# Scores two items ahead in attention, and W2 one expert tile later with overflow tiles mixed in

**Profiler page.** How to read it: one execution, slowest core, us unless ns; L and a number is a source line. 1 busy time by engine, 2 the same in 40 slices (tenths; PEclk the granted TensorE clock), 3 DMA queues, 4 the chain that set the end, 5 groups by cost and what they waited for, 6 DMA issues and landing times.

```text
span 3605.8 us, 57074 instructions; the slowest of 8 cores (3455.0 to 3605.8 us)
## 1 busy us (share of the span) xinstructions
PE 2678.1 (74%) x20992; PEld 1590.7 (44%) x20992; DVE 1098.4 (30%) x1809; ACT 1685.4 (47%) x2151; POOL 343.8 (10%) x350
## 2 busy tenths in 40 slices
PE   5999994666585888888888888888487654667670
PEld 2555552333232555555555555555233333445450
DVE  4656654544610111111111111111243554222224
ACT  2444443321212777778777777777411111222220
POOL 0000000000000000000000000000000233554540
PEclk9999997787897999999999999999798766888885
DMA  7333327121036232314141414111532203658108
GB/s 230 140 131 141 141 94 186 71 70 47 12 129 128 58 67 58 85 40 89 36 89 36 89 36 89 36 37 36 115 90 94 94 12 139 209 193 262 51 1 279
DMA packets 116170, 355.63 MB, mean 99 GB/s; under 512 B 25450, under 2 KB 63082, under 8 KB 100528
## 3 DMA queue, kind: packets, MB, share of 16 engines
q1 hardware_dynamic: 79200, 258.85, 22.0%
q0 software_dynamic: 36704, 93.12, 12.3%
HBM read 375.44 MB, written 166.94 MB: 150 GB/s over the span
## 4 chain that ended last, share of the span: by engine, by line
PE 52%; ACT 17%; DVE 10%; issue 9%; DMA 7%; another core or an unknown queue 4%; ACTq 1%; DVEq 0%; POOL 0%; SPq 0%; POOLq 0%
ACT pT L878 15%; PE PC L937 9%; PE PC L485 6%; PE PA L915 5%; PE PB L476 3%; PE PA L476 3%; PE PB L915 3%; PE PD L937 2%; PE PA L1542 2%; PE PA L724 2%; PE PA L1549 2%; PE PB L1065 2%; PE PB L802 2%; PE PA L805 2%
## 5 line engine op out<-in xcount | busy, mean ns | idle before, releaser
L937 PE MATMUL PC<-vh,pT 128*128 128x129 bf16 x6272 | 570.9, 221 | 224.1 <-ACT pT L878 194.3
L878 ACT ACTIVATE pT<-PA 128x1024 bf16<-128x1024 f32 (+3 forms) x640 | 573.3, 896 | 178.3 <-PE PA L915 119.0
L937 PEld LDWEIGHTS PC<-vh,pT 128*128 128x128 bf16 x6272 | 386.3, 97 | 602.6 <-issue 590.9
L878 ACT ACTIVATE pT<-PB 128x1024 bf16<-128x1024 f32 (+3 forms) x640 | 573.2, 896 | 124.5 <-PE PB L919 53.1
L887 DVE COPY acc<-PC 128x387 f32<-128x387 f32 x64 | 32.9, 556 | 1273.5 <-PE PD L937 1273.5
L915 PE MATMUL PA<-qh,kh 68*128 68x512 bf16 (+3 forms) x1280 | 345.4, 351 | 30.8 <-DMA kh<-KTs 29.5
L937 PE MATMUL PD<-vh,pT 128*128 128x129 bf16 x2432 | 350.4, 222 | 0.0
L915 PE MATMUL PB<-qh,kh 68*128 68x512 bf16 (+3 forms) x1280 | 345.3, 351 | 0.1
L485 PE MATMUL PC<-wslot,hT 128*128 128x512 bf16 x1024 | 233.7, 382 | 4.6 <-DVE wslot L405 4.6
L937 PEld LDWEIGHTS PD<-vh,pT 128*128 128x128 bf16 x2432 | 191.5, 98 | 3.2
L485 PEld LDWEIGHTS PC<-wslot,hT 128*128 128x128 bf16 x1024 | 100.7, 98 | 127.3 <-issue 8.0
(11 more groups left out here) (226 smaller groups left out, 3667.1 us busy)
## 6 DMA issues: line engine op xcount, KB each, us to landing
ewb<-ewp POOLq DMA_DIRECT2D x32, 1536.0 KB, 10.8
ew<-ewb SPq DMA_DIRECT2D x32, 1536.0 KB
xt<-xf SPq DMA_DIRECT2D x16, 2048.0 KB, 9.9
Vs<-vsb SPq DMA_DIRECT2D x16, 1032.0 KB, 3.9
vh<-Vs SPq DMA_DIRECT2D x8, 2064.0 KB, 27.6
KTs<-ktsb SPq DMA_DIRECT2D x16, 1024.0 KB, 4.8
kh<-KTs SPq DMA_DIRECT2D x16, 1024.0 KB, 19.4
yt<-y2s SPq DMA_DIRECT2D x16, 1024.0 KB, 10.7
```

Source lines behind the costliest of these rows:

```text
L878: act.activation(out=PT[n % NPT][:, :, a0 * 128:512], in_=st[:, :, a0 * 128:512], func=AF.Exp, scale=0.125).then_inc(s_ex, 1)
L937: ins = pe.matmul(AVB[i // 3][:, (i % 3) * 129:(i % 3 + 1) * 129], lhsT=PT[n % NPT][:, c, a * 128:(a + 1) * 128], rhs=VH[h % 2][:, t, kb * ...
```

**Old kernel.**

- median of 3 runs: 3613.67 us (3608.7 to 3619.25)
- profiled execution: time, span of its slowest core: 3606.8 us, 3605.8 us
- cores 0 to 3, spans and clock: 3574.7 to 3605.8 us, 0.896 to 0.899
- cores 4 to 7, spans and clock: 3455.0 to 3484.1 us, 0.904 to 0.913
- PE busy: 2678.1 us (74%)
- ACT busy: 1685.4 us (47%)
- DVE busy, POOL busy: 1098.4 us (30%), 343.8 us (10%)
- chain that ended last: PE, ACT, DVE, issue, DMA: 52%, 17%, 10%, 9%, 7%

**Task.**

```python
def diff_attention(q, k, v, lam, slopes):
    ...
    def block(i):
        ...
        sc = jnp.where((dist >= 0)[None, None, None], sc + alibi[None, :, None], -jnp.inf)
        p = jax.nn.softmax(sc, axis=-1)
        a = p[:, :, 0] - lam * p[:, :, 1]
        return jnp.einsum('bhqk,bhkd->bhqd', a.astype(v.dtype), v)
...
def reference(x, ...):
    h = rmsnorm(x, norm1_g[l])
    proj = h @ w_in[l]
    ...
    x = x + merged @ w_out[l]
    h2 = rmsnorm(x, norm2_g[l])
    # per token: group by softmax, the two best of 8 experts in it, weights e_w normalised
    # y = sum over chosen e of weight * ((silu(h2 @ w1[e]) * (h2 @ w3[e])) @ w2[e])
    x = x + hierarchical_moe(h2, w_rg[l], b_rg[l], w_re[l], b_re[l], w1[l], w3[l], w2[l])
```

**Patch.** In attention TensorE now issues the scores of items 0 and 1, and from then on the scores of item n + 2 ahead of AV of item n. In the expert stage W2 of tile i comes behind W1 and W3 of tile i + 1 and the transposes of tile i + 2, on TensorE and in the copies out. The tiles run in a new order: 20 expert tiles, and then overflow and expert tiles in turn. The first two weight loads are issued ahead of the table read, four gathers are issued at the start, and the overflow places are written from tile 0 on.

```diff
@@ -942,9 +942,10 @@
     def b_pe():
         pe.wait_ge(s_kpos, 64)
         b_qk(0)
+        b_qk(1)
         for n in range(8 * NIT):
-            if n + 1 < 8 * NIT:
-                b_qk(n + 1)
+            if n + 2 < 8 * NIT:
+                b_qk(n + 2)
             b_av(n)
         end_stage(pe, 5)

@@ -1122,6 +1123,8 @@
             if s >= 1:
                 rt_store(s - 1)
         rt_store(3)
+        ew_load(0)
+        ew_load(1)
         sp.wait_ge(s_h2st, 64)
         sp.wait_ge(s_fsc, 16 * 32)
         sp.dma_start(out=tabf[:, 0:2 * NE], in_=tabs.rearrange("(p i) o -> p (i o)", p=128)[:, 0:2 * NE]).then_inc(s_tabf, 16)
@@ -1447,12 +1450,29 @@
     s_c2 = sem("y2_added")
     s_out = sem("out_stored")

+
+
+    NFIRST = 20
+    order = list(range(NFIRST))
+    for i in range(max(NE - NFIRST, OVT)):
+        if i < OVT:
+            order.append(NE + i)
+        if NFIRST + i < NE:
+            order.append(NFIRST + i)
+
+    ew_turn = [sum(1 for j in range(i % NEW, i, NEW) if (order[j] < NE) == (order[i] < NE)) for i in range(NTILE)]
+
+    def ew_load(i):
+        e = order[i]
+        if i >= NEW:
+            sp.wait_ge(s_py, 2 * (i - NEW + 1))
+        sp.dma_start(out=EWT[i % NEW][:], in_=ewb[e * 128:(e + 1) * 128, :]).then_inc(s_ew[i % NEW], 16)
+
     def moe_sp():
-        for e in range(NE):
-            if e >= NEW:
-                sp.wait_ge(s_py, 2 * (e - NEW + 1))
-            sp.dma_start(out=EWT[e % NEW][:], in_=ewb[e * 128:(e + 1) * 128, :]).then_inc(s_ew[e % NEW], 16)
-            if e == 20:
+        for i in range(2, NTILE):
+            if order[i] < NE:
+                ew_load(i)
+            if i == NFIRST:
                 sp.wait_ge(s_osc, 16 * 32)
                 sp.dma_start(out=tabf[:, 2 * NE:NHT], in_=tabs.rearrange("(p i) o -> p (i o)", p=128)[:, 2 * NE:NHT]).then_inc(s_tabo, 16)

@@ -1476,40 +1496,41 @@
     def x_gather(i):
         if i >= 3:
             pool.wait_ge(s_xt6, 2 * (i - 3) + 2)
+        t = order[i]
         for hf in range(2):
             pool.indirect_dma_start(out=XG[i % 3][:, hf, :], out_offset=None, in_=h2s,
-                                    in_offset=bass.IndirectOffsetOnAxis(ap=xidx[:, 2 * i + hf:2 * i + hf + 1], axis=0),
+                                    in_offset=bass.IndirectOffsetOnAxis(ap=xidx[:, 2 * t + hf:2 * t + hf + 1], axis=0),
                                     bounds_check=lim["tokens"], oob_is_err=False).then_inc(s_xg[i % 3], 16)

     def moe_pool():
         pool.wait_ge(s_xz, 3)
         pool.wait_ge(s_fix, 1)
-        for i in range(3):
+        for i in range(4):
             x_gather(i)
         for i in range(NTILE):
-            if i + 3 < NTILE:
-                if i + 3 == NE:
+            if i + 4 < NTILE:
+                if i + 4 == NFIRST:
                     pool.wait_ge(s_oth, 1)
-                x_gather(i + 3)
-
-            if 2 <= i < 18:
-                if i == 2:
+                x_gather(i + 4)
+
+            if i < 16:
+                if i == 0:
                     pool.wait_ge(s_oadr, 1)
-                for j in (2 * (i - 2), 2 * (i - 2) + 1):
+                for j in (2 * i, 2 * i + 1):
                     pool.indirect_dma_start(out=tabs, out_offset=bass.IndirectOffsetOnAxis(ap=oadr[:, j // 16, j % 16:j % 16 + 1], axis=0),
                                             in_=rc[:, 64 + j:65 + j], in_offset=None,
                                             bounds_check=lim["places"], oob_is_err=False).then_inc(s_osc, 16)
             pool.wait_ge(s_ya6, i + 1)
             pool.wait_ge(s_yd6, i + 1)
             for hf in range(2):
-                pool.indirect_dma_start(out=y2s, out_offset=bass.IndirectOffsetOnAxis(ap=yidx[:, 2 * i + hf:2 * i + hf + 1], axis=0),
+                pool.indirect_dma_start(out=y2s, out_offset=bass.IndirectOffsetOnAxis(ap=yidx[:, 2 * order[i] + hf:2 * order[i] + hf + 1], axis=0),
                                         in_=YS[i % 2][:, hf, :], in_offset=None,
                                         bounds_check=lim["answers"], oob_is_err=False).then_inc(s_ysc[i % 2], 16)
             j = i + NEW
-            if NE <= j < NTILE:
+            if j < NTILE and order[j] >= NE:
                 pool.wait_ge(s_py, 2 * i + 2)
                 pool.indirect_dma_start(out=EWT[j % NEW][:], out_offset=None, in_=ewb,
-                                        in_offset=bass.IndirectOffsetOnAxis(ap=eidx[:, j - NE:j - NE + 1], axis=0),
+                                        in_offset=bass.IndirectOffsetOnAxis(ap=eidx[:, order[j] - NE:order[j] - NE + 1], axis=0),
                                         bounds_check=lim["weights"], oob_is_err=False).then_inc(s_eo[j % NEW], 16)

     def moe_tx(i):
@@ -1524,15 +1545,24 @@
             if c % 4 == 3:
                 ins.then_inc(s_xt6, 1)

+    def moe_y(i):
+        w2 = EW2[i % NEW]
+        pe.wait_ge(s_hid, i + 1)
+        for hf in range(2):
+            if i >= 1:
+                pe.wait_ge(s_ya6 if hf == 0 else s_yd6, i)
+            for dh in range(2):
+                for fc in range(2):
+                    ins = pe.matmul((PB2 if hf == 0 else PD2)[dh], lhsT=HID[i % 2][:, fc, hf * 128:(hf + 1) * 128],
+                                    rhs=w2[:, fc, dh * 512:(dh + 1) * 512], start=fc == 0, stop=fc == 1)
+            ins.then_inc(s_py, 1)
+
     def moe_pe():
         moe_tx(0)
         for i in range(NTILE):
-            w13, w2 = EW13[i % NEW], EW2[i % NEW]
+            w13 = EW13[i % NEW]
             xt = XTT[i % 2]
-            if i < NE:
-                pe.wait_ge(s_ew[i % NEW], 16 * (i // NEW + 1))
-            else:
-                pe.wait_ge(s_eo[i % NEW], 16 * ((i - NE) // NEW + 1))
+            pe.wait_ge((s_ew if order[i] < NE else s_eo)[i % NEW], 16 * (ew_turn[i] + 1))
             pe.wait_ge(s_xa, i + 1)
             pe.wait_ge(s_xd, i + 1)
             if i >= 1:
@@ -1551,15 +1581,9 @@
             ins.then_inc(s_pb, 1)
             if i + 1 < NTILE:
                 moe_tx(i + 1)
-            pe.wait_ge(s_hid, i + 1)
-            for hf in range(2):
-                if i >= 1:
-                    pe.wait_ge(s_ya6 if hf == 0 else s_yd6, i)
-                for dh in range(2):
-                    for fc in range(2):
-                        ins = pe.matmul((PB2 if hf == 0 else PD2)[dh], lhsT=HID[i % 2][:, fc, hf * 128:(hf + 1) * 128],
-                                        rhs=w2[:, fc, dh * 512:(dh + 1) * 512], start=fc == 0, stop=fc == 1)
-                ins.then_inc(s_py, 1)
+            if i >= 1:
+                moe_y(i - 1)
+        moe_y(NTILE - 1)

     def moe_xt_act(i):
         act.wait_ge(s_xt6, 2 * i + 1)
@@ -1574,14 +1598,25 @@
             act.activation(out=SA[i % 2][:], in_=PA2[0], func=AF.Silu).then_inc(s_si, 1)
             if i + 1 < NTILE:
                 moe_xt_act(i + 1)
-            act.wait_ge(s_py, 2 * i + 1)
-            if i >= 2:
-                act.wait_ge(s_ysc[i % 2], 32 * (i // 2))
-            act.activation(out=YS[i % 2][:, 0, :], in_=PB[:], func=AF.Copy).then_inc(s_ya6, 1)
+            if i >= 1:
+                moe_y_act(i - 1)
+        moe_y_act(NTILE - 1)
+
+    def moe_y_act(i):
+        act.wait_ge(s_py, 2 * i + 1)
+        if i >= 2:
+            act.wait_ge(s_ysc[i % 2], 32 * (i // 2))
+        act.activation(out=YS[i % 2][:, 0, :], in_=PB[:], func=AF.Copy).then_inc(s_ya6, 1)

     def moe_xt_dve(i):
         dve.wait_ge(s_xt6, 2 * i + 2)
         dve.tensor_copy(out=XTT[i % 2][:, 4:8, :], in_=PXT[:, 4:8, :]).then_inc(s_xd, 1)
+
+    def moe_y_dve(i):
+        dve.wait_ge(s_py, 2 * i + 2)
+        if i >= 2:
+            dve.wait_ge(s_ysc[i % 2], 32 * (i // 2))
+        dve.tensor_copy(out=YS[i % 2][:, 1, :], in_=PD[:]).then_inc(s_yd6, 1)

     def moe_dve():
         for i in range(3):
@@ -1595,13 +1630,12 @@
             dve.tensor_tensor(out=HID[i % 2][:].rearrange("p f t -> p (f t)"), in0=SA[i % 2][:], in1=PA2[1], op=ALU.mult).then_inc(s_hid, 1)
             if i + 1 < NTILE:
                 moe_xt_dve(i + 1)
-            dve.wait_ge(s_py, 2 * i + 2)
-            if i >= 2:
-                dve.wait_ge(s_ysc[i % 2], 32 * (i // 2))
-            dve.tensor_copy(out=YS[i % 2][:, 1, :], in_=PD[:]).then_inc(s_yd6, 1)
-            if i == 22:
+            if i >= 1:
+                moe_y_dve(i - 1)
+            if i == NFIRST - 4:
                 dve.wait_ge(s_tabo, 16)
                 rows_dve(2 * NE, NHT).then_inc(s_oth, 1)
+        moe_y_dve(NTILE - 1)
         for b in range(16):
             dve.wait_ge(s_yt[b % NYT], 16 * (b // NYT + 1))
             dve.scalar_tensor_tensor(out=X1[:, b, :], in0=YT[b % NYT][:, 0, :], scalar=CW[:, 0, b:b + 1], in1=X1[:, b, :],
```

**Effect.** Change in run time: -7.7%.

The kernel after takes 3337.59 us (median of 4 runs) against 3611.18; the ratio is 0.9233 with a 95% interval of 0.9183 to 0.9283, some 274 us faster (executions slowed by a lower granted clock on some of the cores are left out of the ratio). The profiled execution after took 3333.9 us.

The account below looks back on a forecast made before the run. The prediction took the longer of TensorE and ScalarE to set attention's pace once scores are always ready. Sum: 3614 - 147 (attention) - 40 (expert stage) = 3427 us, predicted as 3430 us, range 3365 to 3500 us.

Parts of the forecast that it names:

- scores arriving late held up ScalarE: Attention: scores of item n + 1 stand behind AV of item n - 1, every second exponential comes late; ScalarE idle 40 us in 200.
- the next scores would then always be ready, and the longer of the two engines set the pace: Attention, scores of n + 2 issued once exponential n has ended: a full-width item takes about 1.065 us instead of 1.185.
- TensorE needs 1.02 us an item: Attention: TensorE, where it does not wait, gets from one AV to the next in 1.02 us.
- forecast of -147 us for attention: Attention: 107 us off from 896 full-width items, some 40 more from 384 narrower items.
- ScalarE needs 1.02 us an item as well: Attention: the full-width exponentials themselves need 1.02 us on ScalarE.
- a fuller TensorE would be granted 0.96 of the clock: Attention: TensorE almost as full as ScalarE; where 97% busy its granted clock was 0.96, against 0.98 here.
- The strongest way to slower: Attention: clock of 0.80, 1.275 us an item, attention grows by 81 us, to 3695 us; chance of slower 0.03.
- the expert part gives 40 us: Expert stage, about 500 us and 47 tiles: hidden waits and relieved transfers, less a new stall and later weight buffers, -40 us.
- its wait for the hidden activations: Expert stage: TensorE waits 77 us for the hidden activations, which W2 one tile later hides.
- The stall of 10 us: Expert stage: a new stall of some 10 us when the second table is read closer behind its load.
- unnamed waits there are row and weight transfers, which the mixed tiles relieve: Expert stage: 115 us of unnamed waits of VectorE's product, taken for weight and row transfers, relieved by mixed-in tiles with few rows.

**Why the prediction named the right cause and undersized it.**

**The main cause.** Before the change one tile of scores went a round of 2.37 us in which exponential, AV and the next scores followed each other, and two tiles shared that round: 1.185 us an item. With the scores of item n + 2 issued ahead of AV of item n, the 0.45 us of AV drop out of the round, which is left with 1.17 us from the start of the exponential to the start of the scores and 0.75 from there to the next exponential: 1.91 us, 0.955 an item. For 896 full-width items that is 0.23 x 896 = 206 us, and the starts of the exponentials in the two traces add up to the same 206; the attention stage fell from 1423 to 1172 us, so the 384 narrower items gave the other 45. With the attention part alone the kernel took 3356.7 us, some 255 of the 274 us.

**That scores arriving late held up ScalarE: right.** Its busy time rose from 160 to 189 us in 200. Four kernels show the round. An extra 0.08 us matmul ahead of AV in the kernel before lengthened two items from 2.37 to 2.45 us, though TensorE waited 0.32 us in each round. In the kernel after it cost 0.08 us for two items ahead of the scores (2.00) and about 0.04 ahead of AV (1.95). An exponential 0.05 us shorter gave 0.05 us for two items.

**That the next scores would then always be ready, and the longer of the two engines set the pace: wrong.** The pace of 0.955 us an item lies above what either engine needs (about 0.89 on TensorE and 0.92 on ScalarE, both worked out below). Exponentials start 0.92 and 0.99 us apart in turn, so every second one still comes later than ScalarE could start it. The round of one tile sets the pace, and the forecast had no term for it. By itself that would have made the forecast too fast, by 0.035 us an item or some 31 us, and not too slow.

**That TensorE needs 1.02 us an item: wrong, and this is the step that failed.** The forecast took the distance from one AV to the next in the trace before, 2161.64 to 2162.66, as work, since no wait stood beside the second AV, and built 1.065 us an item on it. But the exponential that this AV needed was running:

```profile
2161.49 1.02 ACT L878 ACTIVATE pT<-PA 128x1024 bf16<-128x1024 f32 x1
```

It ended at 2162.51, and AV started 0.15 us later, just as AV at 2161.64 did behind the exponential that ran from 2160.47: that distance held a wait. The scores ahead of this AV had started at 2162.09, 0.57 us earlier; in the kernel after AV follows such scores by 0.43 us. With an extra 0.08 us matmul ahead of AV in the kernel after, TensorE, then the limit itself, took 0.973 us an item, so its need is about 0.89. The forecast of -147 us for attention should have been -251: full-width items 206 instead of 107, narrower ones 45 against 40.

The Trainium skill, page "Perfetto Trace Analysis", section "Tensor Engine Instruction (MATMUL, LD_WEIGHTS)", says that the end shown for a matmul is an estimate and not observed. The rows here agree: two scores matmuls show 0.60 us from 2162.09, past the start of the AV at 2162.66, and the same pair is followed after 0.43 us when nothing holds AV back. With scores shown that long, the row of this AV has no gap in which a wait could stand. So starts are the numbers to subtract, and only where no producer held the second one back.

**That ScalarE needs 1.02 us an item as well: wrong.** Here a shown duration was taken as the need. Starts of full-width exponentials lie 0.92 us apart at the closest in the kernel after, with 1.02 shown for each.

**That a fuller TensorE would be granted 0.96 of the clock: not borne out in the kernel after.** It was busy 195 of 200 us at 1.00. In the run with the extra matmul ahead of the scores a core was at 0.81 with TensorE 99% busy, but other cores of that run were already slowed ahead of attention, and one had TensorE 98% busy at 1.00 for 100 us; whether the load had a part in it is open. The strongest way to slower, a clock of 0.80, did not come about.

**That the expert part gives 40 us: half of it.** Core 3's stage fell by 22 us (479.5 to 457.3), and the change without its attention part is worth about 20. W2 one tile later did remove its wait for the hidden activations, 79.4 us on core 3, but much of that moved to the next thing that W1 needs. Waits of TensorE on core 3 in the expert stage, first of before, then of after:

```profile
PE PB L1560 <- DVE hid L1595: 79.4, 40, 11.9
...
PE PA L1542 <- DVE xtt L1584: 28.0, 12, 5.0
...
PE PA L1542 <- ACT xtt L1566: 3.1, 2, 1.9
```

```profile
PE PA L1572 <- DVE xtt L1613: 52.8, 20, 9.3
PE PA L1572 <- ACT xtt L1590: 37.1, 11, 13.3
```

The 31 us of waits for the transposed rows became 90. The mixed tiles, from which part of the 40 us was to come, gave nothing on the slowest core: with the tiles in the old order the kernel took 3312 and 3328 us, and core 3's stage 457.4 us. The stall of 10 us set against them did not come about on core 3: VectorE turned the second table into indices at 2990.53, right behind a copy that had started at 2989.40 and shows 1.22 us.

**That unnamed waits there are row and weight transfers, which the mixed tiles relieve: not shown for the first part, not borne out for the second.** The unnamed waits of VectorE's product on core 3 fell from 115.2 to 84.1 us, but with the tiles in the old order they were 50.3. In the stage after there are stretches like this one on core 3, where transposes come 0.85 us apart (the 16 of another tile, at 2897.60, show 1.06 us in all), while ScalarE waits 12.6 us for something that the trace does not name:

```profile
2905.03 0.22 PE L1544 MATMUL PC<-ident_b,xg 128*128 128x128 bf16 x1 [0.75 <-issue]
...
2905.89 0.28 PE L1544 MATMUL PC<-ident_b,xg 128*128 128x128 bf16 x2 [0.64 <-issue]
2906.74 0.22 PE L1544 MATMUL PC<-ident_b,xg 128*128 128x128 bf16 x1 [0.58 <-issue]
...
2914.85 0.60 ACT L1598 ACTIVATE sa<-PA 128x512 f32<-128x512 f32 x1 [12.64 <-remote]
```

TensorE waits for all rows of a tile ahead of its first transpose, so the rows that it transposes here had landed. What slows it stays open.

**What to carry to other kernels.**

Where two engines hand a pair of buffers back and forth, follow one buffer round by the starts of its instructions: an item can't take less than that round divided by the number of buffers (here 1.91 us by two), even where each engine alone needs less, and work that can be ordered after the refill of the buffer leaves the round. Before taking a distance between two starts as an engine's need, look whether the producer that it waits for ended just before; a missing wait in a row does not say that there was none. A wait taken off an engine counts only as far as the next wait on it does not grow; here an expert stage kept most of what it lost.

**What was not expected of the hardware.**

- Two full-width exponentials on ScalarE, shown with 1.02 us each, start 0.92 us apart at the closest; the shown duration is not the least distance of two starts.
- The same expert stage takes much longer on some cores than on others: 452.6 to 479.5 us on cores 0 to 3 and 341.5 to 347.3 on cores 4 to 7 before, and after alike. Which cores are slow seems to go with the chip and not with the kernel. The runs with the attention part alone, with the tiles in the old order and with extra work in the kernel after were all made on one chip, and there cores 0 to 3 are the slow ones. On another chip the kernel before with the extra matmul ahead of AV had cores 4 to 7 slow (448.2 to 472.6 us against 341.8 to 348.1), and the kernel before itself had its longer spans on them too (3573 to 3603 us against 3446 to 3485). With the shorter exponential on that chip cores 0 and 1 were slow as well (431.5 and 409.6 us). This difference of over 100 us is larger than anything that the expert part of the change moved, and its cause was not found.
